# Neighbourhood attention on one Trainium2 core: turns by a scaled table, an earlier split of an output projection's second unit, and adaLN fills in two banks

## What was changed

1. **Turns in `na`.** VectorE no longer scales `prob` (128x512, twice per item). It writes `flip` times the reciprocal of the sum into `half` (128x128, twice per item), and `probn_ready` follows that. The turn is no longer a transpose but an ordinary float32 matmul, with the same block of `prob` as the stationary operand and the scaled `flip` as the moving one.
2. **The tail of `na`.** `NA_LEAD` goes from (29, 31) to (27, 29), `NA_REST` from (30, 33) to (30, 32).
3. **Fills.** Where two fills are made, the second goes to a bank of its own, straight after the first, and waits for `ada_added` in place of `ada_rows`. The first fill's `ada_out` moves into `shift`, ahead of chunk 3; its `ada_turn` moves into `together`, after k = 4, into the first fill's bank.

```diff
--- before.py
+++ after.py
@@ -589,7 +589,7 @@
         DA_STEPS = range(-8, 38)
         OUT_STEP = 30
         DA_LEAD, DA_REST = 30, 32
-        NA_LEAD, NA_REST = (29, 31), (30, 33)
+        NA_LEAD, NA_REST = (27, 29), (30, 32)
 
         def da_unit(n):
 
@@ -679,6 +679,9 @@
                 return [(adaw[ADA_HEAD - 1], 0, DC)]
             return [(scratch[:, 9 * T:16 * T].rearrange("p (k n) -> p k n", k=7), 0, 7),
                     (bigc[:, 10:11, 0:ADA_N], 7, 8)]
+
+        def fill_banks(to):
+            return (psum[0], psum[1]) if to in ("da", "na") else (psum[6], psum[7])
 
         def chunks_of(parts):
             return [dst[:, k - k0, :] for dst, k0, k1 in parts for k in range(k0, k1)]
@@ -883,13 +886,15 @@
                                        "vh", "aa", "ada", "adat", "p", "sq2", "half", "summed", "root", "uh")}
             mm = nc.tensor.matmul
 
-            def ada_mul(w, landed, value, o=psum[6], ks=range(DC)):
+            def ada_mul(w, landed, value, o=psum[6], ks=range(DC), beside=False):
 
                 if ks[0] == 0:
                     n = tl["ada"].now()
                     tl["ada"].up()
                     pe.wait_ge(landed, value)
-                    if not isinstance(n, int) or n:
+                    if beside:
+                        pe.wait_ge(ada_added, tl["adat"].now())
+                    elif not isinstance(n, int) or n:
                         pe.wait_ge(ada_rows, n)
                 for k in ks:
                     for j in range(4):
@@ -920,7 +925,7 @@
             fills = [Tally() for j in range(2)]
             ada_landed = [0]
 
-            def fill_mul(st, j, o, ks=range(DC)):
+            def fill_mul(st, j, o, ks=range(DC), beside=False):
                 parts = fill_parts(st, j)
                 if j == 0 and st in ADA_STAGES:
                     if ks[0] == 0:
@@ -930,7 +935,7 @@
                     return
                 if ks[0] == 0:
                     fills[j].up(16 * len(parts))
-                ada_mul(chunks_of(parts), fill_in[j], fills[j].now(), o, ks)
+                ada_mul(chunks_of(parts), fill_in[j], fills[j].now(), o, ks, beside)
 
             def bank(pool, frees):
                 b, full, free = pool.take()
@@ -1086,7 +1091,7 @@
                 if n < 2:
                     spare(psum[7], 4)
                 spread(T - c0, 0)
-                o, turned = (psum[0], psum[1]) if to in ("da", "na") else (psum[6], psum[7])
+                o, second = fill_banks(to)
                 if n == 2:
                     fill_mul(st, 0, o, range(5))
                 else:
@@ -1094,9 +1099,9 @@
                 spread(T - c0, 4 + c0 // P)
                 if n == 2:
                     fill_mul(st, 0, o, range(5, DC))
-                    ada_turn(turned)
-                if n:
-                    fill_mul(st, n - 1, o)
+                    fill_mul(st, 1, second, beside=True)
+                elif n:
+                    fill_mul(st, 0, o)
                 else:
                     spare(psum[7], 10)
 
@@ -1142,6 +1147,8 @@
                 for k in range(1, DC):
                     by_high(k)
                     by_low(k - 1)
+                    if k == 4 and FILLS.get(run[run.index(st) - 1]) == 2:
+                        ada_turn(fill_banks(st)[0])
                 by_low(DC - 1)
                 if turn:
                     ada_turn()
@@ -1356,7 +1363,8 @@
                             pe.wait_ge(probn_ready, probn0 + n + 1)
                         pe.wait_ge(tr_free, TR0 + m)
                         for kt in range(TT):
-                            ins = nc.tensor.transpose(psum[6][:, kt * P:kt * P + P], prob[:, n % 2, j, kt * P:kt * P + P], flip)
+                            ins = mm(psum[6][:, kt * P:kt * P + P], prob[:, n % 2, j, kt * P:kt * P + P],
+                                     half[:, n % 2, j * P:j * P + P], start=True, stop=True)
                         ins.then_inc(tr_full, 1)
                     if m == NA_OUT:
                         for b in range(2):
@@ -1859,9 +1867,6 @@
                     for dst, k0, k1 in fill_parts(st, j):
                         act.dma_start(dst, ada_cols[l][:, k0:k1, c * ADA_N:(c + 1) * ADA_N]).then_inc(fill_in[j], 16)
 
-            def fill_bank(to):
-                return psum[0] if to in ("da", "na") else psum[6]
-
             def ada_out(o=psum[6], *free):
                 n = tl["ada"].now()
                 tl["ada"].up()
@@ -1890,9 +1895,11 @@
                 act.wait_ge(p_ready, tl["p"].up())
                 scaled(l, sub, DC - 1, streams)
 
-            def shift(l, sub, streams, ks=range(DC)):
-
-                for k in ks:
+            def shift(l, sub, streams, row=None):
+
+                for k in range(DC):
+                    if k == 3 and row is not None:
+                        ada_out(row)
                     act.wait_ge(n_ready, tl["n"].up())
                     for whole in range(2 if k < DC - 1 else 1):
                         for s in streams:
@@ -2285,9 +2292,10 @@
                     if st == run[0]:
                         head_shift()
                     else:
-                        shift(l, sub, [0, 1] if st == "na" else streams)
+                        shift(l, sub, [0, 1] if st == "na" else streams,
+                              fill_banks(st)[0] if FILLS.get(run[run.index(st) - 1]) == 2 else None)
                     if st not in ADA_STAGES and FILLS.get(run[run.index(st) - 1]):
-                        ada_out(fill_bank(st))
+                        ada_out(fill_banks(st)[FILLS[run[run.index(st) - 1]] - 1])
                 if st in ADA_STAGES:
                     act.wait_ge(ada_full, tl["ada"].n + 1)
                     ada_load(tl["ada"].n + 1, None, 0)
@@ -2380,8 +2388,6 @@
                         if k == DC - 1:
                             lead_columns()
                     last_scaled(l, sub, streams)
-                    if FILLS.get(st) == 2:
-                        ada_out(fill_bank(run[run.index(st) + 1]))
                 elif st in ("da", "na"):
                     if st == "da":
                         da_heads()
@@ -2771,7 +2777,7 @@
                 dve.sem_inc(free, 1)
                 dve.sem_inc(free2, 1)
                 if FILLS.get(st) == 2:
-                    ada_add(psum[1] if to in ("da", "na") else psum[7])
+                    ada_add(fill_banks(to)[0])
                 if to in SUB:
                     dve.wait_ge(n1_half, tl["cols"].up())
                     rest_columns(b, 0, w_half)
@@ -2894,8 +2900,8 @@
                         dve.wait_ge(exp_ready, exp0 + n + 1)
                         do(V.reciprocal(rsum[:, b, 1, :], rsum[:, b, 0, :]))
                         for h in range(2):
-                            x = prob[:, b, h, :]
-                            do(V.tensor_scalar(x, x, rsum[:, b, 1, h:h + 1], None, ALU.mult), *([probn_ready] if h else []))
+                            do(V.tensor_scalar(half[:, b, h * P:h * P + P], flip, rsum[:, b, 1, h:h + 1], None, ALU.mult),
+                               *([probn_ready] if h else []))
                     if m - 1 > -7 and split_unit(*da_unit(m - 1)):
                         rest_next()
                     p, r = divmod(m - 5, 4)
```

## What the kernel has to compute

```
s = jnp.concatenate([s_ctx, s_lat.reshape(B, H, GRID_W, kr * GRID_W)], axis=-1)
p = jax.nn.softmax(s, axis=-1).astype(vx.dtype)
...
return (jnp.einsum('bhqc,bchd->bqhd', p_ctx, vc)
        + jnp.einsum('bhqrk,brkhd->bqhd', p_lat, vb))
```

## Where the time went without the edit

| | us |
|---|---|
| median of three runs (lowest, highest) | 2299.44 (2298.68, 2300.31) |
| the profiled execution, its own time | 2303.47 |
| its span, first to last instruction | 2301.6 |
| stage `na`, steps 0 to 23 of the loop | about 1500 to 1618.5 |
| its tail | about 1618.5 to 1646.3 |
| handovers with two fills (starts) | about 417, 1085, 1455 |

### Its profile

One profiled execution on the slowest core, in us unless ns is written; L12 is line 12 of the kernel. 1 busy time (PEld: TensorE's weight loads), 2 busy tenths in 40 slices (PEclk: granted clock), 3 DMA queues, 4 the chain that ended last, 5 costly groups with the idle time before them and its releaser, 6 DMA issues.

```text
span 2301.6 us, 39429 instructions
## 1 busy us (share of the span) xinstructions
PE 2248.9 (98%) x14134; PEld 1922.0 (84%) x14134; DVE 1451.6 (63%) x2070; ACT 997.2 (43%) x1454; POOL 34.6 (2%) x35
## 2 busy tenths in 40 slices
PE   8999999999999999999999999999899999999998
PEld 6788888887778888888888888788799989989998
DVE  5873577766768862777532335766664577857765
ACT  4222324544455222226422224544554457555653
POOL 0000000000000000000000000000000000000000
PEclk9999999999999999999999999999999999999999
DMA  9674555321134654554332435422255645215321
GB/s 317 208 211 119 150 174 184 118 70 60 38 92 135 204 154 114 178 165 146 104 89 85 111 92 160 131 91 92 86 153 165 187 142 156 75 38 166 101 74 56
DMA packets 403609, 298.70 MB, mean 130 GB/s; under 512 B 13454, under 2 KB 369556, under 8 KB 403348
## 3 DMA queue, kind: packets, MB, share of 16 engines
q1 hardware_dynamic: 370154, 231.59, 34.6%
q10 hardware_dynamic: 33322, 65.34, 8.7%
HBM read 295.84 MB, written 1.06 MB: 129 GB/s over the span
## 4 chain that ended last, share of the span: by engine, by line
PE 84%; DVE 7%; ACT 4%; issue 3%; DMA 1%; SPq 1%; ACTq 0%; DVEq 0%; POOL 0%; POOLq 0%
PE banks L1113 23%; PE banks L1115 23%; PE banks L1114 23%; PE banks L1403 2%; ACT wh L1909 1%; DVE wl L2618 1%; PE banks L1130 1%; PE banks L1061 1%; PE banks L1137 1%; PE banks L896 1%; PE banks L1237 1%; PE banks L967 1%; PE banks L1344 1%; PE banks L1268 1%; PE banks L1352 1%
## 5 line engine op out<-in xcount | busy, mean ns | idle before, releaser
L1113 PE MATMUL banks<-uR,wh 128*128 128x512 f32 (+2 forms) x2188 | 758.5, 347 | 9.7 <-DVEq L2457 3.9
L1114 PE MATMUL banks<-uR,wh 128*128 128x512 f32 (+2 forms) x2188 | 746.9, 341 | 0.0
L1115 PE MATMUL banks<-uR,wl 128*128 128x512 f32 (+2 forms) x2188 | 746.8, 341 | 0.0
L2618 DVE TENSOR_TENSOR wl<-wraw,wh 128x2048 fp32r<-128x2048 f32 (+2 forms) x198 | 414.7, 2095 | 323.3 <-ACTq L1838 312.5
L1909 ACT ACTIVATE wh<-wraw 128x2048 fp32r<-128x2048 f32 (+3 forms) x203 | 357.4, 1761 | 428.8 <-PE banks L1115 378.0
L1113 PEld LDWEIGHTS banks<-uR,wh 128*128 128x128 f32 (+1 forms) x2188 | 415.9, 190 | 65.9 <-issue 8.9
L1115 PEld LDWEIGHTS banks<-uR,wl 128*128 128x128 f32 (+1 forms) x2188 | 415.9, 190 | 47.3
L1114 PEld LDWEIGHTS banks<-uR,wh 128*128 128x128 f32 (+1 forms) x2188 | 416.2, 190 | 44.2
L1113 PE MATMUL banks<-gR,wh 128*128 128x512 f32 (+1 forms) x704 | 256.8, 365 | 2.1 <-DVEq L2457 2.1
L1115 PE MATMUL banks<-gR,wl 128*128 128x512 f32 (+1 forms) x704 | 255.3, 363 | 0.0
L1114 PE MATMUL banks<-gR,wh 128*128 128x512 f32 (+1 forms) x704 | 255.2, 363 | 0.0
(11 more groups left out here) (355 smaller groups left out, 2644.4 us busy)
## 6 DMA issues: line engine op xcount, KB each, us to landing
wraw<-in_ffn_w_in SPq DMA_DIRECT2D x173, 512.0 KB, 5.1
ada_buf<-in_ada_w ACTq DMA_DIRECT2D x24, 1280.0 KB, 6.0
wraw<-in_w_in SPq DMA_DIRECT2D x56, 512.0 KB, 4.7
wraw<-in_ffn_w_out SPq DMA_DIRECT2D x64, 384.0 KB, 4.0
wraw<-in_ffn_w_out SPq DMA_DIRECT2D x64, 320.0 KB, 4.5
ada_buf<-in_ada_w ACTq DMA_DIRECT2D x24, 768.0 KB, 4.6
wraw<-in_da_w_in SPq DMA_DIRECT2D x24, 512.0 KB, 4.6
wraw<-in_na_w_in SPq DMA_DIRECT2D x24, 512.0 KB, 4.5
```

Source lines behind the costliest of these rows:

```text
L1113: mm(o, a[0], b[0], start=first, stop=False)
L1114: mm(o, a[0], b[1], start=False, stop=False)
L1115: return mm(o, a[1], b[0], start=False, stop=last)
L2618: do(V.tensor_tensor(wl[:, s, 0:n], wraw[:, s, 0:n], wh[:, s, 0:n].bitcast(F32), ALU.subtract), w_lo)
```

## Measured

Change in run time: +0.36%.

| | before | after |
|---|---|---|
| median, us | 2299.06 (8 runs, 2296.88 to 2302.64) | 2307.51 (8 runs, 2305.66 to 2310.39) |
| profiled execution's own time, us | 2303.47 | 2307.0 |
| span, us | 2301.6 | 2305.2 |

The ratio is 1.0036, with a 95% interval of 1.0026 to 1.0045: the changed kernel is slower by 8.45 us (6.0 to 10.3). The forecast was +7.35 us, from the 2299.44 us of the three runs shown ahead of it to 2306.8.

A forecast was written before the change was run, and what follows sets the result against it. TensorE, busy for 98% of the span, was taken as the bound. Loop +10.1, tail -1.75 and handovers -1.0 summed to +7.35 us: 2306.8 us from 2299.44, with a range over the cases of 2302.3 to 2312.3.

The forecast's parts named there:

- The price of a turn: Neighbourhood stage, TensorE: four ordinary matmuls at 0.92 us replace four transposes at 0.385, 0.535 us more per turn.
- the hybrid token's 0.90 us: Hybrid stage: one token's four float32 matmuls, eight instructions, take 0.90 us; taken as the model for a new turn.
- The cover: Steps 0 to 22: longer turns absorb about 2.2 of 2.3 us of TensorE waits, leaving the loop +10.1 us.
- The tail: Neighbourhood stage from the turn of step 23: -0.35 us as walked and -1.4 from the clock, together -1.75.
- The walk: Tail from the end of unit 23, stepped through at full clock with both edits: net -0.35 us.
- priced at -1.4: Tail, second lower-clock stretch (1646.3 to 1650): assumed to go, where it slows about 15 matmuls by 0.09 us each.
- The handovers: Three handovers with the second fill in its own bank: 0.37 us gained at the first two, 0.24 third, sum -1.0.
- Weight loads as the pace (1): Turns in `na`: weight loads set their pace, so they cost no more; 2293.6 us, faster; 4%.
- the spread's price (2): Turns in `na` cost 1.05 us, as in a postnorm's spread; +11.2 us, 2310.7; 16%.
- four times (4): Turns in `na`: an ordinary float32 matmul takes four times a transpose, 1.54 us per turn; 2325.7 us; 3%.
- ScalarE ahead of the exponentials (3): Tail: ScalarE's 1.06 us half delays TensorE more than walked, clock drops; tail +1.0 to +2.0, total 2310.0; 14%.
- A net gain from tail and handovers of more than walked (5): Tail and handovers give more, or an unseen loop wait covers turns; +2 to +4.5 us, 2302.9; 12%.

The follow-up runs named there:

- e5: Kernel before, with turns as ordinary float32 matmuls against the unscaled `flip` and VectorE still scaling `prob` in place; 2312.50 us, ratio 1.0058.
- e6: Kernel before, with VectorE writing the small scaled tables instead of scaling `prob`, turns still transposes against plain `flip`, softmax division left out; 2297.71 us, ratio 0.9998.
- e2: Kernel before with only the fills changed (second fill in its own bank); 2297.47 us, ratio 0.9994.
- e7: Changed kernel with transposes and the scaling of `prob` in place restored, keeping the new fills and earlier weight halves; 2297.62 us, ratio 0.9995.
- e8: As e7, with `NA_LEAD` at (23, 25) in place of (27, 29); 2297.77 us, ratio 0.9997.
- e3: Kernel before with only the weight halves moved: `NA_LEAD` (27, 29), `NA_REST` (30, 32); 2297.02 us, ratio 0.9993.

## Afterwards

### Why the prediction was right

The time, 2307.51 us, is 0.7 us from the forecast, and the cause is the one forecast: the turns in a loop that TensorE bounds. But that the number came so near is luck in part: the loop was booked 1.5 us too dear and the tail 2.4 us too cheap, and the two errors offset each other.

- **The price of a turn.** Forecast 0.535 us more, within 0.49 to 0.70; measured 0.48, just under the lower end. The step that was mis-sized took the hybrid token's 0.90 us for every turn and added 0.02; at the odd steps of the loop a turn takes 0.81. The four times of the Trainium skill ("TensorE: Matmul & The Clock Gate", section "Terms") didn't show: the trace has 0.865 against 0.385, 2.25 times.
- **The cover.** Forecast that 2.2 of 2.3 us of waits go; none is left in the loop. That VectorE's saving is worth nothing there was right (e5, e6). The loop: forecast +10.1, measured +8.6.
- **The tail.** Forecast -1.75; the two profiled traces show -0.5, but the same code in e2 gives 26.95 instead of 28.16, and by that the changed kernel's 27.66 is +0.7. "A tail longer than before" was one of the prediction's own signs of being wrong, and by e2 it is there. The walk itself held: item 14's first turn, item 14's product, the last part k came at 1638.07, 1642.98 and 1650.56, where the walk moved by the 4.77 us of the later start (VectorE's copy behind unit 23, 1618.33 and 1623.10) gives 1638.2, 1643.2 and 1650.7. What failed is the clock: the walk at full clock was set against an execution that had two stretches at the lower clock, which e2, with the same code there, has at neither place. The first was worth 1.2 us; e7 and e8, with transposes alone, have a full clock throughout. The second, priced at -1.4, is worth about half: from the last part k to GpSimd's next operation it is 23.72 us before and 23.06 after, while the next sums wait for VectorE 2.16 us instead of 1.58. e6 has a stretch at the same place (0.55 from 1644.3 to 1648) and the same 23.72; the eight traces without one have 22.46 to 23.27. Whether the longer turns keep the clock up is open: a lower clock within the tail or right behind it shows in four of the six traces with transposes there (before, e2, e3, e6) and in none of the four with ordinary matmuls, at one execution each.
- **The handovers.** Forecast -1.0; by the milestones -0.3 and -0.4 for the first two. Over the third, from GpSimd's operation at 1452.77 to the first turn at 1501.41, four of the five traces with part 3 take 47.61 to 47.74 us and three of the five without it 47.85 to 47.91, so about -0.2; the other three (e7 48.55, before 48.64, e6 50.09) are longer by steps of unknown cause. At the first, `together` starts 0.9 us earlier, not 0.70, and VectorE's pace takes back the difference, as walked: TensorE's next wait for VectorE ends 34.39 us after the milestone before (448.78) and 34.05 after (448.12).
- **The sum.** Loop +8.6, tail +0.7, handovers -0.9: +8.4, against +8.45 by the medians, whose interval is +6.0 to +10.3.
- **Rivals.** Weight loads as the pace (1), the spread's price (2) and four times (4) fall by the turn's distance. ScalarE ahead of the exponentials (3) does cost TensorE a wait of 0.97 us, as walked, no more, and the clock doesn't drop; but the tail's +0.7 is nearer to this rival's +1.0 to +2.0 than to the forecast's -1.75. A net gain from tail and handovers of more than walked (5) falls by the distances.

### What to carry to other kernels

Before work is moved off an engine with slack, look at which engine pays: here 0.4 us per item off VectorE cost 0.96 us per item on a TensorE that had 2% of slack in the loop. Even in the tail, where VectorE was the bound up to item 14, it gave 1.2 us and cost 1.9 behind it, where TensorE took over. An instruction that looks alike can be another one: in these traces a float32 transpose is one matmul, an ordinary float32 product two; count them in a row of the kind before replacing one by the other. And don't book a stretch of lower clock as something that a change removes, unless a second execution of the old code has it at the same place.

### What the runs showed of the hardware

- An ordinary float32 matmul with a 128x128 stationary block and 128 moving columns takes 0.20 to 0.23 us in a row of four, two instructions each; the transpose of the same block takes 0.09 to 0.10 us, one instruction. The same four take 0.81 us at the odd steps of the loop, behind a projection unit, and 0.92 at the even ones, behind the scores, and in the tail; what makes the difference wasn't tried.
- The lower clock came at 1634.5 to 1640 and 1646.3 to 1650 in one execution of the tail (0.69, 0.54) and at 1623 to 1627 in another of the same code (0.64, e2). With the earlier halves it came at 1622 to 1628 in one execution (0.72, e3) and not at all in another of the same tail (e7).
- Executions differ by steps of 1 to 2 us in stretches where their code is the same. Before is 1.2 to 1.8 us longer than all the others between 414 and 505 us (0.3 of it from the fills where they have part 3); e5 and e8 both lose 1.5 us between GpSimd's milestones at 2056.86 and 2089.70 and 0.8 between 2143.34 and 2154.61 (positions of before), which no other trace does. Their cause wasn't tried.
